# A hybrid decoder step on one core: the cached values of the second half are loaded from GpSimd's queue

## The chip, the cores and the metric

The kernel runs on one core of a Trainium2 chip. The metric is the device time of one execution in microseconds (us). The core's engines are named as the profile names them: PE (TensorE, matrix products), DVE (VectorE), ACT (ScalarE), POOL (GpSimd) and SP (SyncE, which here only issues transfers). Each engine works through its own instructions in order; engines are tied to each other by semaphores.

## The reference, cut to what matters

One layer of a decoder trunk is computed for two groups of requests that share the weights: a prompt of 512 tokens, and 8 sample requests of 4 tokens each with 1024 cached positions.

```python
def decoder_layer(x, c, lw, rel_bias, past):
    mod = (silu(c) @ w_ada + b_ada)                 # shift, scale, gate for 3 sub-layers
    h = x + 0.5 * mod[:, 0, 2] * swiglu(modulate(x, ...), w_ffn1_gu, w_ffn1_down)
    mix, state = token_mixer(modulate(h, ...), lw, rel_bias, past)
    h = h + mod[:, 1, 2] * mix
    h = h + 0.5 * mod[:, 2, 2] * swiglu(modulate(h, ...), w_ffn2_gu, w_ffn2_down)

def token_mixer(u, lw, rel_bias, past):
    q, kv_c, kv_s, kv_w, g_nsa, h_cv, b_cv, c_cv, g_merge = split_projection(u, lw['w_in'])
    # attention in three branches: compressed blocks, selected blocks, sliding window;
    # sample requests read cached rows: pages by a page table, and a window of 512
    o_nsa = nsa_prompt(...) or nsa_sample(..., cache_c, cache_s, win_buf, page_table, ...)
    y_cv, conv_new = short_conv(h_cv, b_cv, c_cv, lw['w_conv'], conv_buf)
    merged = g_merge[0] * (o_nsa @ w_nsa_out) + g_merge[1] * (y_cv @ w_conv_out)
    return merged @ w_out, ...
```

For the sample requests the selected and window branches need, for each request, 8 pages of 128 cached rows (the page's number stands in a table) and 4 tiles of window rows, once as keys for the scores and once as values for the output.

## The kernel before, in words

Every dense weight is loaded raw as a tile of 128 x up to 1024, split by ACT into a rounded high part (`wh`, L862) and by DVE into the low rest (`wl`, L1192), and multiplied on PE in three products (L1779, L2066). Raw tiles go through 4 buffers, split tiles through 2. A weight tile is called a unit and has a number: `U_WIN` (23 tiles of the input projection), `U_CO` (8 of the convolution's output), `U_MG` (16 of the merge gates), and so on. `load(u)` on SP waits until the low part of unit u - 4 is done, then issues the tile's transfer.

The sample attention is done in two halves of 4 requests (`hb` 0 and 1), in steps `s_step(hb, k)` that each engine places among the units of the projections: k = 0 to 3 are score products (compressed, window, two groups of pages), 4 and 5 the selection and the probabilities, 6 and 7 turn them, 8 is the product with the values (L1962, L1971), 9 turns its result. Half 1 begins at unit 20 of `U_WIN`; steps 0 to 5 stand by the last three units of it and the first units of `U_CO`, 6 and 7 by units `U_CO`+4 and +5. After the last unit of `U_CO`, PE does `fill(KD)`, which is unit `U_MG`+0 (L2066), then `s_step(1, 8)`, the first scores of the prompt's attention (L2080), and then fills of the next `U_MG` units between the prompt's attention jobs.

Keys and values of the cached rows pass through one buffer, `kv` (4 requests x 12 tiles of 128 x 128). It is filled four times: keys of half 0, values of half 0, keys of half 1, values of half 1. Each filling is 4 window transfers (256 KB, L667) and 32 page transfers (64 KB, L675), with the page numbers read into registers, 4 at a time (L672). All are issued by SP, in the order in which its program lists them among the weight loads; the values of half 1 follow a wait for `s_work`, which says that PE is done with the keys of half 1:

```python
                elif m == 6:
                    e.wait_ge(s_work, S_ITEMS + 4)
                    cached_window(1, 1)
                elif m == 7:
                    cached_pages(1, 1, 0)
```

The second group of pages stands behind the load of `U_MG`+0, and behind `U_MG`+2 come the two tables of position bias for the prompt's scores (`toep_g`, 1 MB each, L741). PE's step 8 waits for the three semaphores `kv_in` before its first product with cached values.

POOL in this stretch has only small work: it copies the convolution's state out after unit 22 of `U_WIN` (L832, L834), and then, in the loop over `n`, multiplies and adds the merge gate for each of 8 tiles (L814, L816) as ACT's gates (L1049) come; from the third gate on, ACT waits for POOL's sum two gates earlier (`mb_ready`).

Of the kernel before, what the change touches and what calls it, by code (L numbers as in the profile page):

```python
# [35 lines left out]
NPG = PAST // PAGE  # L36
NPHYS = 80
# [78 lines left out]
def build(nc, d):  # L116

    with ExitStack() as ctx:
# [3 lines left out]
        def sem(name):  # L122
            return ctx.enter_context(nc.semaphore(name))
# [289 lines left out]
        att_bias_in = sem("att_bias_in")  # L413
        toepg_in = sem("toepg_in")
        kv_in = [sem(f"kv_in{i}") for i in range(3)]
        v_used = sem("v_used")
        qb_ready = sem("qb_ready")
        s_work = sem("s_work")
# [127 lines left out]
        def _(sp_):  # L546
# [168 lines left out]
            for m in range(KD):  # L715
                load(U_CO + m, d["w_co"][m])
                if m == 1:
                    e.wait_ge(v_used, 1)
                    cached_window(1, 0)
                elif m in (2, 3):  # L720
                    cached_pages(1, 0, m - 2)
                elif m == 4:
                    e.wait_ge(conv_packed, 2)
                    e.dma_start(d["conv_s"].rearrange("p c b q -> p (c b q)"), conv_st[:, 0:CONV_S]).then_inc(out_done, 16)
                    e.dma_start(d["conv_p"].rearrange("p c j -> p (c j)"), conv_st[:, CONV_S:CONV_END]
                                ).then_inc(out_done, 16)
                elif m == 6:
                    e.wait_ge(s_work, S_ITEMS + 4)
                    cached_window(1, 1)
                elif m == 7:  # L730
                    cached_pages(1, 1, 0)
            for x in range(2 * KD):
                load(U_MG + x, d["w_in"][23 + x])
                if x >= KD:
                    e.dma_start(d["win_old"][x - KD], d["win_src"][x - KD]).then_inc(win_sent, 16)
                if x == 0:
                    cached_pages(1, 1, 1)
                elif x == 2:
                    e.wait_ge(unit_used, U_MG)
                    for g in range(2):  # L740
                        e.dma_start(toep_g[g][:, :, :], d["toep"][:, GQ * g:GQ * g + GQ, :]).then_inc(toepg_in, 16)  # L741
# [26 lines left out]

        @block.gpsimd
        def _(e):  # L770
            e.memset(csil[:, :, :], 0.0).then_inc(csil_zero, 1)
            e.memset(vec[:, V_END:V_PAD], 0.0).then_inc(pad_zero, 1)
            e.memset(ones[:, :], 1.0)

            def sum_squares(n):


                e.memset(ssq[:, :], 0.0).then_inc(ssq_ready, 1)
                if n == 0:
                    e.wait_ge(x_in[0], 16)  # L780
                    for k in range(4):
                        e.wait_ge(ssq_ready, 1 + k)
                        e.tensor_tensor(sq[:, :], h[:, k, :], h[:, k, :], ALU.mult).then_inc(sq_ready, 1 if k < 3 else 4)
                        e.wait_ge(sq_ready, 1 + k)
                        e.tensor_tensor(ssq[:, :], ssq[:, :], sq[:, :], ALU.add).then_inc(ssq_ready, 1 if k < 3 else 4)
                    return
                with e.Fori(0, KD - 1) as k:
                    if n:
                        e.wait_ge(h_ready, 8 * (n - 1) + 1 + k)
                    e.wait_ge(ssq_ready, 8 * n + 1 + k)  # L790
                    e.tensor_tensor(sq[:, :], h[:, bass.ds(k, 1), :].rearrange("p o t -> p (o t)"),  # L791
                                    h[:, bass.ds(k, 1), :].rearrange("p o t -> p (o t)"), ALU.mult).then_inc(sq_ready, 1)
                    e.wait_ge(sq_ready, 7 * n + 1 + k)
                    e.tensor_tensor(ssq[:, :], ssq[:, :], sq[:, :], ALU.add).then_inc(ssq_ready, 1)

            def modulate_samples(n):

                for k in range(KD):
                    c = 8 * n + k
                    t3 = work(k)[:, TP:T].rearrange("p (b q) -> p b q", b=NB)  # L800
                    s3 = smod[:, k % 4, :].rearrange("p (b q) -> p b q", b=NB)
                    gain = mods[:, 24 * n + 8 + k, 1:NMOD].unsqueeze(2).broadcast_to([P, NB, SQ])
                    shift = mods[:, 24 * n + k, 1:NMOD].unsqueeze(2).broadcast_to([P, NB, SQ])
                    e.wait_ge(nt_ready, c + 1)
                    e.tensor_tensor(s3, t3, gain, ALU.mult).then_inc(ns_part, 1)
                    e.wait_ge(ns_part, c + 1)
                    e.tensor_tensor(t3, s3, shift, ALU.add).then_inc(ns_mod, 1)

            for n in range(4):
                if n == 2:  # L810
                    for m in range(KD):
                        e.wait_ge(gate_free, m + 1)
                        e.wait_ge(psum_free, O_CO + m + 1)
                        e.tensor_tensor(sgB[:, m % 2, :], sgB[:, m % 2, :], mB(m), ALU.mult).then_inc(gated, 1)  # L814
                        e.wait_ge(gated, m + 1)
                        e.tensor_tensor(mB(m), mB(m), sgB[:, m % 2, :], ALU.add).then_inc(mb_ready, 1)  # L816
                    e.wait_ge(mb_ready, KD)
                    e.wait_ge(p_pv, TR0[-1])
                    e.memset(csil4[:, :, :], 0.0).then_inc(csil4_zero, 1)
                    for m in range(KD):  # L820
                        e.wait_ge(psum_free, O_NSA + m + 1)
                        e.tensor_tensor(work(m), work(m), mB(m), ALU.add).then_inc(m_ready, 1)
                if n > 0:
                    e.wait_ge(ssum_ready, n)
                sum_squares(n)
                if n < 2:
                    e.wait_ge(mods_ready, n + 1)
                if n < 3:
                    modulate_samples(n)
                if n == 1:  # L830
                    e.wait_ge(psum_free, O_WIN + 22)
                    e.tensor_copy(conv_st[:, 0:CONV_S].rearrange("p (c b q) -> p c b q", c=KC, b=NB),  # L832
                                  fulls[:, :, :, 2:2 + SQ]).then_inc(conv_packed, 1)
                    e.tensor_copy(conv_st[:, CONV_S:CONV_END].rearrange("p (c j) -> p c j", c=KC),  # L834
                                  fullp[:, :, TP:TP + 2]).then_inc(conv_packed, 1)


        @block.scalar
# [822 lines left out]
        def _(e):  # L1661
# [255 lines left out]
            def s_step(hb, k):  # L1917
# [29 lines left out]
                elif k in (6, 7):  # L1947
                    e.wait_ge(s_prob, 2 * hb + 2)
                    for q in (2 * (k - 6), 2 * (k - 6) + 1):
                        e.wait_ge(s_free, base + 5 + max(q - 1, 0))  # L1950
                        if q == 1:
                            e.wait_ge(gv_copied, 3)
                        for x in range(4 * q, min(4 * q + 4, 15)):
                            a, n = (P * x, P) if x < 8 else (S_WIN + P * (x - 8), P) if x < 12 else \
                                (PAST, TS) if x == 12 else (S_WIN + WIN, TS) if x == 13 else (S_CMP, NC)
                            ins = e.transpose(PS[0:n, turned_bank(q), P * (x % 4):P * (x % 4) + P], ss[:, a:a + n], ident)
                        ins.then_inc(s_work, 1)
                elif k == 8:
                    e.wait_ge(s_free, base + S_ITEMS)

                    for br in range(2):
                        mm(bank[:, 0:P], pT[0:TS, 12 + br, :], vn[0:TS, br, 4, :], start=(br == 0), stop=False,  # L1962
                           skip_group_check=True)
                    for x in range(3):
                        e.wait_ge(kv_in[x], KV_IN[x] * (2 * hb + 2))
                    for x in range(13):
                        for b in range(4):
                            rows = slice(32 * b, 32 * b + 32)
                            p_x, v_x = (pT[:, x, rows], kv[:, b, x, :]) if x < 12 else \
                                (pT[0:NC, 14, rows], vc[:, 4 * hb + b, :])  # L1970
                            ins = mm(PS[rows, S_BANK, 0:P], p_x, v_x, start=False, stop=(x == 12),  # L1971
                                     skip_group_check=True)
                    ins.then_inc(v_used, 1)
                elif k == 9:
                    e.wait_ge(s_sum, hb + 1)
                    e.transpose(bank[:, 0:P], sx[:, :], ident).then_inc(s_out, 1)
# [311 lines left out]
```

## Time and profile before

| | us |
|---|---|
| median of 3 runs | 1448.97 (1443.75 to 1449.43) |
| the profiled execution | 1449.46 |
| its span, first to last instruction | 1447.7 |
| PE busy in the span | 1390.2 |
| DVE busy | 537.5 |
| ACT busy | 411.0 |
| POOL busy | 122.7 |

Times within the trace count from the start of the span. The 1.8 us between the span and the execution's own time lie around the span. A busy time counts the engine's instructions without the issuing of transfers; the queue of an engine that issues is written with a q (SPq).

### The profile page before, as it was taken

The page shows a single profiled execution, that of the slowest core. Times are in us where ns is not written, and L with a number is a line of the kernel's source. Part 1 is how long each engine was busy: PE and PEld are TensorE (multiplying, and loading weights), DVE is VectorE, ACT ScalarE, POOL GpSimd, SP SyncE. Part 2 cuts the span into 40 slices and gives each one's busy share as a digit, 9 for nine tenths or more (in the row PEclk, how much of TensorE's full clock was granted, in tenths as well). Part 3 has the DMA queues.
Part 4 walks back from the last instruction along what each step waited for, and adds up shares of the span by engine and source line. Part 5 has one row for each costly group of instructions (what it writes and reads, how often), then busy time and mean ns, then how long its engine had stood idle before and what let it go on. Part 6 is the DMA issues. An engine that isn't in the chain of part 4 may idle for free.

```text
span 1447.7 us, 25953 instructions
## 1 busy us (share of the span) xinstructions
PE 1390.2 (96%) x10792; PEld 1286.3 (89%) x10792; DVE 537.5 (37%) x1089; ACT 411.0 (28%) x717; POOL 122.7 (8%) x136
## 2 busy tenths in 40 slices
PE   5899999999999999999999999999999999999996
PEld 1788888999999999999888787889899999999996
DVE  2442322233222125446445635554533333333233
ACT  2422222222111124222124555532522222221111
POOL 3100000000101001000002210033300000001110
PEclk9899999999999999999999999999999999999998
DMA  9447666326333223534354221072122222222331
GB/s 351 149 155 284 215 222 215 103 85 213 96 117 110 70 74 109 179 135 131 121 147 188 87 88 44 23 226 78 55 91 87 89 88 87 88 69 81 89 87 63
DMA packets 97546, 180.56 MB, mean 125 GB/s; under 512 B 13958, under 2 KB 47366, under 8 KB 96431
## 3 DMA queue, kind: packets, MB, share of 16 engines
q1 hardware_dynamic: 97454, 179.27, 38.1%
q8 instruction: 67, 1.10, 0.3%
q14 instruction: 25, 0.20, 0.0%
HBM read 173.11 MB, written 10.28 MB: 127 GB/s over the span
## 4 chain that ended last, share of the span: by engine, by line
PE 89%; SPq 4%; DVE 3%; DMA 2%; issue 1%; ACT 1%; POOL 0%; DVEq 0%; POOLq 0%; ACTq 0%
PE PS L1779 64%; PE PS L2066 7%; PE PS L1703 4%; PE PS L1794 3%; PE PS L2080 2%; PE PS L1743 2%; PE PS L2092 2%; SPq L675 2%; PE PS L2108 2%; DMA ada<-in_w_ada 1%; SPq L569 1%; PE PS L1971 1%; PE PS L2004 0%; PE PS L1760 0%; DVE wl L1192 0%
## 5 line engine op out<-in xcount | busy, mean ns | idle before, releaser
L862 ACT ACTIVATE wh<-raw 128x1024 fp32r<-128x1024 f32 (+2 forms) x211 | 199.8, 947 | 795.1 <-PE PS L1779 759.9
L1192 DVE TENSOR_TENSOR wl<-raw,wh 128x1024 fp32r<-128x1024 f32 (+2 forms) x211 | 236.2, 1119 | 508.7 <-ACT wh L862 508.2
L1779 PE MATMUL PS<-uh,wh 128*128 128x272 f32 x1680 | 352.5, 291 | 3.1 <-ACT sg L943 1.9
L1779 PE MATMUL PS<-uh,wl 128*128 128x272 f32 x1680 | 347.5, 288 | 0.0
L1779 PE MATMUL PS<-ul,wh 128*128 128x272 f32 x1680 | 346.4, 288 | 0.0
L1779 PEld LDWEIGHTS PS<-uh,wh 128*128 128x128 f32 x1680 | 263.6, 188 | 27.3 <-issue 22.4
L1779 PEld LDWEIGHTS PS<-ul,wh 128*128 128x128 f32 x1680 | 264.0, 189 | 0.0
L1779 PEld LDWEIGHTS PS<-uh,wl 128*128 128x128 f32 x1680 | 262.3, 189 | 0.0
L1779 PE MATMUL PS<-hh,wh 128*128 128x272 f32 x704 | 147.2, 290 | 1.8 <-DVE tmp L1307 0.9
L1779 PE MATMUL PS<-hh,wl 128*128 128x272 f32 x704 | 145.7, 288 | 0.0
L1779 PE MATMUL PS<-hl,wh 128*128 128x272 f32 x704 | 145.2, 288 | 0.0
L1779 PEld LDWEIGHTS PS<-hh,wh 128*128 128x128 f32 x704 | 111.1, 188 | 2.8 <-DVE tmp L1307 1.1
L1779 PEld LDWEIGHTS PS<-hl,wh 128*128 128x128 f32 x704 | 110.6, 188 | 0.0
L1779 PEld LDWEIGHTS PS<-hh,wl 128*128 128x128 f32 x704 | 109.9, 189 | 0.0
L791 POOL TENSOR_TENSOR sq<-h 128x544 f32 x21 | 23.4, 1116 | 839.7 <-DVE h L1262 839.7
L1703 PE MATMUL PS<-ch,w 128*128 128x256 f32 x256 | 58.7, 387 | 0.0
L2066 PE MATMUL PS<-uh,wh 128*128 128x272 f32 x256 | 56.3, 301 | 0.0
L1703 PEld LDWEIGHTS PS<-ch,w 128*128 128x128 f32 x256 | 48.7, 193 | 6.7
L2066 PE MATMUL PS<-ul,wh 128*128 128x272 f32 x256 | 53.2, 289 | 0.0
L2066 PE MATMUL PS<-uh,wl 128*128 128x272 f32 x256 | 53.1, 289 | 0.0
L1307 DVE TENSOR_TENSOR tmp<-sg,PS 128x544 f32<-128x544 f32 x22 | 15.9, 721 | 94.0 <-PE PS L1779 92.8
L1057 ACT ACTIVATE sp<-sp,stp 128x128 f32<-128x128 f32 (+7 forms) x96 | 44.7, 470 | 14.4 <-DVE stp L1583 14.3
(269 smaller groups left out, 1449.5 us busy)
## 6 DMA issues: line engine op xcount, KB each, us to landing
raw<-in_w_gu SPq DMA_DIRECT2D x88, 512.0 KB, 3.5
ada<-in_w_ada SPq DMA_DIRECT2D x32, 1024.0 KB, 5.6
raw<-in_w_in SPq DMA_DIRECT2D x39, 512.0 KB, 4.1
raw<-in_w_dn SPq DMA_DIRECT2D x32, 384.0 KB, 3.1
raw<-in_w_dn SPq DMA_DIRECT2D x32, 320.0 KB, 3.0
ch<-in_cmp_pages SPq DMA_DIRECT2D x64, 128.0 KB, 2.3
kv<-in_sel_pages SPq DMA_DIRECT2D x128, 64.0 KB, 1.9
kv<-in_win_tiles SPq DMA_DIRECT2D x16, 256.0 KB, 4.2
```

What stands on the lines that cost most here:

```text
L675: e.dma_start(kv[:, b, 4 * part + j, :], d["sel_pages"][v][bass.ds(r, 1)].rearrange("o p n -> (o p) n")).then_inc(kv_in[1 + part], 16)
L862: e.activation(wh[:, u % SPLITS, 0:n, :], raw[:, u % RAWS, 0:n, :], ACT.Copy).then_inc(hi_ready, 1)
L1057: e.activation(sp[j % 3][:, r, 0:n], sp[j % 3][:, r, 0:n], ACT.Exp, bias=stp[:, j % 3, 0, r:r + 1], accum_out=stp[:, j % 3, 1, r:r + 1]).t ...
L1192: e.tensor_tensor(wl[:, u % SPLITS, 0:n, :], raw[:, u % RAWS, 0:n, :], f(wh[:, u % SPLITS, 0:n, :]), ALU.subtract).then_inc(lo_ready, 1)
L1703: ins = mm(PS[:, 4 + p % 2, 1 - m:257 - m].rearrange("p (g j n) -> p g j n", g=2, n=8), w1[:, c, 8 * m + lp, :], cache_rows(t)[:, :, lp, c ...
L1743: ins = mm(PS[32 * q:32 * q + 32, ada_bank(g), 0:n], cond[:, k, :], w, start=(k == 0), stop=(k == KD - 1), skip_group_check=True)
L1779: ins = mm(o[:, a, :], w[:, u % SPLITS, k, :], x[:, k0 + k, HT * a:HT * a + HT], start=(first and k == 0 and w is wh and x is xh), stop=(l ...
L1794: ins = mm(o[:, a, :], w[:, (u + v) % SPLITS, k, :], x[:, k, HT * a:HT * a + HT], start=(k == 0 and w is wh and x is xh), stop=(k == nk - ...
L2066: ins = mm(o[:, a, :], w[:, (U_MG + x) % SPLITS, k, :], u[:, k, HT * a:HT * a + HT], start=(k == 0 and w is wh and u is uh2), stop=(k == K ...
L2080: mm(score_psum(j, s), qT[rows, r, P * i:P * i + P], keys, start=True, stop=True).then_inc(p_scores, 1)
L2092: ins = e.transpose(PS[0:n, TURN_BANK[tr % 2], P * s:P * s + P], sp[j % 3][:, s, P * kt:P * kt + n], ident)
L2108: ins = mm(PS[64 * g:64 * g + 64, PV_BANK, 2 * P * rp:2 * P * rp + 2 * P].rearrange("p (b q) -> p b q", b=2), v, prob[:, g], start=(br == ...
```

## The change

The 36 transfers of the values of half 1 are taken out of SP's program and issued by POOL, behind its copies of the convolution's state and ahead of its gate products, with the same wait for `s_work`. They count on semaphores of their own, `kv1_in`, and step 8 waits for these in half 1. POOL reads the page table into its own registers. Everything else stays on SP: raw weights, keys, the values of half 0, the bias tables.

```diff
+        kv1_in = [sem(f"kv1_in{i}") for i in range(3)]
...
-                elif m == 6:
-                    e.wait_ge(s_work, S_ITEMS + 4)
-                    cached_window(1, 1)
-                elif m == 7:
-                    cached_pages(1, 1, 0)
             for x in range(2 * KD):
                 load(U_MG + x, d["w_in"][23 + x])
                 if x >= KD:
                     e.dma_start(d["win_old"][x - KD], d["win_src"][x - KD]).then_inc(win_sent, 16)
-                if x == 0:
-                    cached_pages(1, 1, 1)
-                elif x == 2:
+                if x == 2:
                     e.wait_ge(unit_used, U_MG)
...
         @block.gpsimd
         def _(e):
+            value_regs = [e.alloc_register(f"value_page{j}") for j in range(4)]
...
                     e.tensor_copy(conv_st[:, CONV_S:CONV_END].rearrange("p (c j) -> p c j", c=KC),
                                   fullp[:, :, TP:TP + 2]).then_inc(conv_packed, 1)
+                    e.wait_ge(ptab_in, 16)
+                    e.wait_ge(s_work, S_ITEMS + 4)
+                    for b in range(4):
+                        e.dma_start(kv[:, b, NPG:NPG + 4, :], d["win_tiles"][1, 4 + b]).then_inc(kv1_in[0], 16)
+                    for part in range(2):
+                        for b in range(4):
+                            j0 = (4 + b) * NPG + 4 * part
+                            e.load(value_regs, ptab[0:1, j0:j0 + 4])
+                            for j in range(4):
+                                r = e.snap(value_regs[j], min_val=0, max_val=NPHYS - 1)
+                                e.dma_start(kv[:, b, 4 * part + j, :],
+                                            d["sel_pages"][1][bass.ds(r, 1)].rearrange("o p n -> (o p) n")
+                                            ).then_inc(kv1_in[1 + part], 16)
...
                     for x in range(3):
-                        e.wait_ge(kv_in[x], KV_IN[x] * (2 * hb + 2))
+                        if hb:
+                            e.wait_ge(kv1_in[x], KV_IN[x])
+                        else:
+                            e.wait_ge(kv_in[x], KV_IN[x] * 2)
```

## Rows read from the trace of the kernel before

**Rows 1.** The page: busy us, share of the span, instructions of each engine.
```profile
PE 1390.2 (96%) x10792; PEld 1286.3 (89%) x10792; DVE 537.5 (37%) x1089; ACT 411.0 (28%) x717; POOL 122.7 (8%) x136
```

**Rows 2.** PE's waits, 560 to 850 us: us in total, times, longest.
```profile
PE PS L1779 <- DVE wl L1192: 3.7, 2, 2.4
PE PS L1971 <- DMA kv<-in_sel_pages: 3.5, 1, 3.5
PE PS L2092 <- DVE sp L1599: 3.0, 2, 2.4
...
```

**Rows 3.** PE's timeline: start, duration, instructions, idle time before them.
```profile
688.24 5.35 PE L1971 MATMUL PS<-kv,pT 128*32 128x128 f32 x96 [3.45 <-DMA kv<-in_sel_pages]
...
729.16 1.07 PE L1940 MATMUL PS<-kv,qb 128*32 128x512 f32 x8
...
762.09 2.83 PE L1971 MATMUL PS<-kv,pT 128*32 128x128 f32 x96
...
765.75 0.52 PE L2066 MATMUL PS<-uh,wh 128*128 128x272 f32 x2
...
776.24 1.02 PE L2092 MATMUL PS<-cst,sp 128*7 128x128 f32 x4 [2.37 <-DVE sp L1599]
```

**Rows 4.** SP's queue on the timeline, 665 to 800 us: start, us, issues.
```profile
731.86 1.85 SPq L667 DMA_DIRECT2D kv<-in_win_tiles  x4
...
737.79 9.88 SPq L675 DMA_DIRECT2D kv<-in_sel_pages  x16
...
748.67 9.61 SPq L675 DMA_DIRECT2D kv<-in_sel_pages  x16
758.34 0.90 SPq L608 DMA_DIRECT2D raw<-in_w_in  x2
759.28 0.90 SPq L741 DMA_DIRECT2D toep_g<-scr_toep  x2
```

**Rows 5.** The page: transfers by line, KB each, us from issue to landing.
```profile
kv<-in_sel_pages SPq DMA_DIRECT2D x128, 64.0 KB, 1.9
```

**Rows 6.** Timelines of ACT and of DVE, 741 to 800 us.
```profile
762.39 1.06 ACT L862 ACTIVATE wh<-raw 128x1024 fp32r<-128x1024 f32 x1 [8.72 <-DMA raw<-in_w_in]
...
785.94 0.63 ACT L1049 ACTIVATE sgB<-PS 128x544 f32<-128x544 f32 x1 [2.42 <-PE PS L2066]
...
763.49 1.22 DVE L1192 TENSOR_TENSOR wl<-raw,wh 128x1024 fp32r<-128x1024 f32 x1 [7.19 <-ACT wh L862]
769.82 0.17 DVE L1579 CUSTOM_DVE_ANT_0 sp<-PS,toep_g 128x7 f32<-128x7 f32 x1 [5.11 <-DMA toep_g<-scr_toep]
...
770.29 0.17 DVE L1583 TENSOR_SCALAR stp<-stp 128x4 f32<-128x4 f32 x1
...
772.77 0.17 DVE L1579 CUSTOM_DVE_ANT_0 sp<-PS,toep_g 128x7 f32<-128x7 f32 x1 [0.34 <-PE PS L2080]
...
773.23 1.02 DVE L1583 TENSOR_SCALAR stp<-stp 128x4 f32<-128x4 f32 x1
```

**Rows 7.** Windows: busy time of each engine, then granted clock, DMA share, GB/s.
```profile
688.20:693.50 5.30, 5.26 (x96) 4.92 (x96) 0.81 (x2) 0.00 (x0) 0.00 (x0) 0.50 0.50 182
...
776.90:779.30 2.40, 2.40 (x13) 2.40 (x12) 2.26 (x14) 1.10 (x4) 0.00 (x0) 0.55 0.23 51
...
730.00:762.00 32.00, 28.66 (x217) 28.07 (x213) 16.28 (x33) 6.73 (x12) 0.00 (x0) 0.95 0.54 161
```

**Rows 8.** POOL's timeline from 600 us, and one of its groups by line.
```profile
714.35 0.19 POOL L834 COPY conv_st<-fullp 128x8 f32<-128x8 f32 x1
764.05 1.86 POOL L814 TENSOR_TENSOR sgB<-sgB,mB_first 128x544 f32<-128x544 f32 x1 [49.51 <-ACT sgB L1049]
765.99 1.36 POOL L816 TENSOR_TENSOR mB_first<-mB_first,sgB 128x544 f32<-128x544 f32 x1
772.89 1.34 POOL L814 TENSOR_TENSOR sgB<-sgB,mB_first 128x544 f32<-128x544 f32 x1 [5.54 <-ACT sgB L1049]
...
L791 POOL TENSOR_TENSOR sq<-h 128x544 f32 x21 | 23.4, 1116 | 839.7 <-DVE h L1262 839.7
```

## The prediction, made before the changed kernel was run

> **What bounds the kernel now.** I read the page first: PE is busy 96% of the span [rows 1], so a change in loading pays only where PE stands still. The second view is the list of PE's waits from 560 to 850 us, the stretch with the cached attention and the merge gates. Its longest are few: 3.7 us for weight parts from DVE, 3.5 us for one page of cached values, 3.0 us for probabilities [rows 2]. The third view, PE's timeline, places them [rows 3]. The 3.45 us wait for a page is in the first half, before the value product at 688.24, which the diff leaves on SP. The second half's value product, 762.09, has no idle time before it. So the transfers that are moved cost PE nothing today.
>
> SP's timeline says how close that is [rows 4]. The four window loads go out from 731.86, 16 page loads from 737.79 (9.88 us, so 0.62 us for one with its share of table reads), 16 more from 748.67 to 758.28. A page lands 1.9 us after its issue [rows 5], so the last at about 760.2, and PE asks at 762.09: 1.9 us spare.
>
> **What is removed from SP.** 4 window issues (1.85 us), 32 page issues with their table reads (9.88 and 9.61 us), and the wait for the score products. The raw weights behind them go out earlier: U_MG+0 was issued between the two groups of pages, U_MG+1 and U_MG+2 at 758.34, the two bias tables at 759.28 [rows 4]. Who is late because of these? ACT stood 8.72 us for U_MG+1 and split it at 762.39; DVE had its low part at 763.49 plus 1.22, that is 764.71 [rows 6]. PE wants it at 765.75 [rows 3], 1.04 us later. DVE stood 5.11 us for the bias tables until 769.82 [rows 6]. But the wait of PE that comes next, 2.37 us before 776.24 [rows 3], is for probabilities whose chain on DVE also needs the second round of scores (they follow PE's fill of 765.75 and are read at 772.77 [rows 6]), so earlier tables alone don't shorten it. I therefore take 0 us for SP's relief. Its bound: all of the 2.37 us and the slow clock behind it (granted 0.55 for the 2.4 us from 776.9 [rows 7], 1.1 us lost), together 3.5 us gained, 0.24%. A loss on SP has no place: it only loses instructions.
>
> **What is added on POOL.** Two waits, 8 table reads and 36 DMA issues. The first wait (page table) has been met since the start. The second is met when the second group of page scores ends, 729.16 plus 1.07, so 730.23 [rows 3]; POOL has been idle since 714.35 plus 0.19 [rows 8], so nothing is queued behind its wait but the gate products, the first of which ran at 764.05 when ACT's gate was there. SP came to the same point only at 731.86, so POOL starts 1.6 us sooner.
>
> The trace of before has no DMA issued by POOL, so its pace is bounded by rows. From below: SP's 0.62 us a page and 0.46 us a window load (1.85 for 4 [rows 4]); 32 and 4 of these end at 730.23 + 21.7 = 751.9, landed at 753.8, 8 us ahead of PE: 0 us. From above: as if POOL could begin a page only when the last had landed, 1.9 us each [rows 5], 68.4 us for 36; the last lands at 730.23 + 68.4 + 1.9 = 800.5, a stall of 38.4 us. Between them I take 1.1 us. That is the geometric mean of the two ends (1.09), and about what POOL takes for one of its own passes over 128 partitions, 1.12 us [rows 8]; it is a choice, not a measurement. The table reads are inside it, as in SP's 0.62.
>
> The Trainium skill, "DMA: Bandwidth & Descriptors", section "Specifications", gives about 1 us to the first byte for a DMA from GpSimd and 0.6 us from sync. If the pace stood in that ratio, 0.62 would become 1.03 us, and by this estimate the sum would be 9.6 us instead of the 12.1 below; no row here shows a GpSimd DMA.
>
> **The sum.** 36 issues at 1.1 are 39.6 us: POOL is done at 769.8, the last page lands at 771.7. PE arrives at 762.09, so it stalls 9.6 us, where it stood 0 before. A stall of this kind has a second price that the first half shows: after the 3.45 us wait the granted clock was 0.50 from 688.2 to 693.5 [rows 7], the 1.2 GHz level, and the same 96 products took 5.35 us instead of 2.83 [rows 3]. That is 2.5 us more. 9.6 + 2.5 = 12.1 us. PE's order is fixed and it takes its work in that order, so all that stands behind the value product moves by as much, and no later wait is long enough to give it back: the 2.37 us wait before 776.24 hangs on scores that PE computes after the stall.
>
> The profiled execution took 1449.46 us (span 1447.7), 0.5 us over the median 1448.97. 1449.46 + 12.1 gives 1461.5 us, 0.8% more.
>
> What POOL's lateness does not touch: the gate products. POOL would start them at 769.8 instead of 764.05, and the first pair took 1.86 + 1.36 us [rows 8], so mb_ready comes at 773.0; the first to wait for it is ACT's third gate, 785.94 before [rows 6]. The cover is 12.9 us, and the stall moves that gate back too.
>
> **The rivals.**
>
> *Hidden anyway (not slower).* POOL issues fast enough. The point from which this decides: 762.09 - 1.9 - 730.23 = 29.96 us for 36 issues, 0.83 us each. Below that PE never stands, and the time is 1449.5, or down to 1446 with the bound above. Between 0.83 and 0.96 us the loss is there but under 0.5% (7.2 us: 4.7 of stall, 2.5 of clock; (29.96 + 4.7) / 36). For it: SP needs only 0.62, and a small copy on POOL lasts 0.19 us (714.35 [rows 8]). Against it: no row shows POOL issuing anything, and its work over 128 partitions takes 1.1 to 1.9 us.
>
> *POOL and DVE get in each other's way (slower still).* At 773.23 DVE's small TENSOR_SCALAR took 1.02 us, against 0.17 at 770.29 [rows 6], while POOL ran a gate product from 772.89 to 774.23 [rows 8]. If POOL's issues met the same and made no progress while DVE was busy, 16.28 us of the 32 from 730 to 762 [rows 7], POOL would be done at 786.1 and the last page landed at 788.0: a stall of 25.9 and 2.5 of clock, 28.4 us, 1477.9. Against it: only part of DVE's instructions show the effect, and DVE too is idle half of the time and through most of the stall.
> The Trainium skill, "SBUF — State Buffer", section "Who interferes with whom", speaks against this change by the same rule: GpSimd writes the descriptors of its DMAs through the port pair that it shares with VectorE, and is kept out while VectorE holds the pair. By that rule the trace agrees that the two engines delay each other (1.02 against 0.17 us), but it can't show it for descriptors.
>
> *SP's relief pays more than I see (faster).* The earlier weights would have to save PE over 7.2 us. Of PE's three longest from 560 to 850 us [rows 2] only the 3.0 us for probabilities lie behind the moved transfers. I see no room.
>
> *The move does nothing for SP.* If SP waits for free raw buffers in place of issuing, its next loads go out hardly earlier. That is so in part (each load waits for DVE to be done with the buffer's last weights), and the price is the 0 us that I took.
>
> **How the numbers follow.** About 0.5% is what a measurement of this kernel can tell from no change. POOL between 0.96 and 1.4 us an issue, the forecast: 0.45, giving 1457 to 1472. Slower than that, by the lock or by a longer issue: 0.17, around 1478. Hidden, or a loss under 0.5%: 0.35, 1446 to 1456. Faster by over 0.5%: 0.03. So slower 0.62, same 0.35, faster 0.03. The range goes from 1446 (hidden, with the whole bound of gain) to 1478 (the lock's price, or 1.55 us an issue); outside are the upper half of the slow case, the fast one, and some scatter at the low end. The likeliest case alone is 1457 to 1472.
>
> **What would show it.** In the profile after: 36 DMA issues on POOL's queue from about 730.3, at 1.1 us each, ending near 770; SP free of them, with U_MG+0, +1 and +2 all issued before 750, each when DVE has done the low part four units earlier; the value product of the second half some 9 us late, with a wait for a page of cached values before it, and a granted clock near 0.5 behind it; POOL's first gate product about 770. If the issues take under 0.83 us there is no wait and I am wrong in the pace alone. If the wait is there but the total is not longer, the step that fails is that nothing later gives time back. If the issues come in bursts that avoid DVE's instructions, the lock is right.

## The result: 1% slower

The changed kernel takes 1461.61 us, median of 4 runs (1460.12 to 1464.43), against 1447.41 us for the kernel before in the same comparison: a ratio of 1.0104, 95% interval 1.0087 to 1.0122. The forecast was 1461.5 us.

The page of the changed kernel lists a new queue beside SP's (packets, MB, share of 16 engines):

```profile
q1 hardware_dynamic: 92270, 176.12, 37.1%
q0 software_dynamic: 1344, 3.15, 0.7%
```

Its list of transfers says what goes over it (KB each, us from issue to landing):

```profile
kv<-in_sel_pages POOLq DMA_DIRECT2D x32, 64.0 KB, 2.4
kv<-in_win_tiles POOLq DMA_DIRECT2D x4, 256.0 KB, 3.9
```

A page issued by POOL lands after 2.4 us in the median, where SP's took 1.9 [rows 5]. PE's timeline of the changed kernel, around the value product of the second half (start, duration, instructions, idle time before them):

```profile
758.31 0.71 PE L1970 MATMUL PS<-vn,pT 32*128 32x128 f32 x4
770.26 4.92 PE L1982 MATMUL PS<-kv,pT 128*32 128x128 f32 x96 [11.24 <-DMA kv<-in_sel_pages]
...
776.01 0.52 PE L2077 MATMUL PS<-uh,wh 128*128 128x272 f32 x2
...
786.49 1.02 PE L2103 MATMUL PS<-cst,sp 128*7 128x128 f32 x4 [2.37 <-DVE sp L1607]
```

The product now waits 11.24 us for a page, and then takes 4.92 us where it took 2.83 [rows 3]: 2.09 us more, at a granted clock of 0.55, near the 1.2 GHz level (first row of the windows below). Together that is 13.3 us. From the start of step 8 (758.31, and 761.46 in the kernel before) to the next fill it is 17.70 us against 4.29, 13.4 more, so the stretch is accounted for. What follows repeats the kernel before: the wait of 2.37 us for probabilities is there again, and the two traces take 10.48 and 10.49 us from the fill to it [rows 3]. Nothing is given back. (The spans differ by 11.6 us: this execution was 3 us ahead when it came to this place, and lost 1.3 us behind it, 1.05 of them at once: the stretch from that wait's end to PE's next product with probabilities took 5.88 us, 786.49 to 792.37, where it took 4.83 before, at a granted clock of 0.56 in place of 0.71.)

POOL's timeline shows where the 11.24 us come from. Each row is a run of issues without a pause; the bracket is the idle time before it.

```profile
727.84 2.30 POOL L834 DMA_DIRECT2D kv<-in_win_tiles  x4 [16.37 <-PE PS L1948]
730.41 1.74 POOL L841 DMA_DIRECT2D kv<-in_sel_pages  x3 [0.27 <-issue]
734.39 0.54 POOL L841 DMA_DIRECT2D kv<-in_sel_pages  x1 [2.24 <-issue]
735.35 1.88 POOL L841 DMA_DIRECT2D kv<-in_sel_pages  x3 [0.42 <-issue]
739.32 0.53 POOL L841 DMA_DIRECT2D kv<-in_sel_pages  x1 [2.09 <-issue]
740.29 2.33 POOL L841 DMA_DIRECT2D kv<-in_sel_pages  x4 [0.44 <-issue]
743.03 1.13 POOL L841 DMA_DIRECT2D kv<-in_sel_pages  x2 [0.41 <-issue]
748.05 1.16 POOL L841 DMA_DIRECT2D kv<-in_sel_pages  x2 [3.88 <-issue]
...
753.12 1.15 POOL L841 DMA_DIRECT2D kv<-in_sel_pages  x2 [0.22 <-issue]
760.58 0.53 POOL L841 DMA_DIRECT2D kv<-in_sel_pages  x1 [6.31 <-issue]
...
767.53 1.17 POOL L841 DMA_DIRECT2D kv<-in_sel_pages  x2 [2.10 <-issue]
768.71 1.34 POOL L809 TENSOR_TENSOR sgB<-sgB,mB_first 128x544 f32<-128x544 f32 x1
```

From 727.84 to 768.70 are 40.9 us for 36 issues, 1.13 us each, almost the 1.1 of the prediction. But no issue takes 1.1 us. One takes 0.53 us in the median and 0.71 at most; a pause of some 0.4 us comes with each table read; and five long pauses, 2.24, 2.09, 3.88, 6.31 and 2.10, make 16.6 us. Without these POOL would have been done at 752.1.

The windows of the changed kernel (busy time of PE, PE's weight loads, DVE, ACT, POOL, then granted clock, DMA share, GB/s) show the slow clock behind the stall (first row) and the longest pause (second row). POOL's issues, unlike SP's, count as its busy time in them. In the longest pause DVE is busy for 0.50 of 6.30 us, so DVE does not hold POOL up there. The transfers run at 395 GB/s.

```profile
770.20:775.10 4.90, 4.84 (x96) 4.68 (x96) 0.00 (x0) 0.00 (x0) 1.27 (x1) 0.55 0.01 3
...
754.30:760.60 6.30, 4.72 (x37) 4.38 (x35) 0.50 (x1) 1.57 (x2) 0.02 (x1) 1.00 0.98 395
```

What runs there are loads that SP, freed of the pages, issued earlier: the bias tables at 752.42, which went out at 759.28 before [rows 4], and behind them three raw weights at 753.26, 753.74 and 754.93 (the first three of the x5 below). The three raw weights from 737.21 are not among them: between 746 and 752 the transfers had fallen to 49 to 82 GB/s.

```profile
737.21 6.28 SPq L609 DMA_DIRECT2D raw<-in_w_in  x3
752.42 0.80 SPq L735 DMA_DIRECT2D toep_g<-scr_toep  x2
753.26 35.05 SPq L609 DMA_DIRECT2D raw<-in_w_in  x5
```

**The theory to test.** The kernel reserves 1024 bytes of each partition for the descriptors of POOL's transfers (`dynamic_dma_scratch_size`, the last lines of the file). The first long pause comes after 7 issues: the scratch is full and POOL waits until something has landed, and SP's early loads make that landing late. The rivals: DVE keeps POOL out, or each issue has a cost of its own.

The Trainium skill, "DMA: Bandwidth & Descriptors", sections "Terms" and "The descriptor swizzle", gives 16 bytes to a descriptor and, for one transfer of 1 MiB to 128 partitions, 9 write descriptors per engine. If the smaller transfers here (64 and 256 KB) need as many, then by an estimate from these figures 1024 bytes are 64 places and hold 7 transfers, 512 bytes hold 3 and 2048 hold 14. The trace agrees with the 7, and E3 below with the 3; E1 below got to 18, not 14.

### The profile page after: what moved, and what is told of

The parts are those of the page before. It is cut to its first block, busy times and chain, and to the rows that moved or that the text cites. A ratio compares the mean times of both kernels' runs of the same rounds, so it can differ in the third digit from the quotient of the medians.

```text
span 1459.3 us, 25956 instructions
## 1 busy us (share of the span) xinstructions
PE 1389.6 (95%) x10792; PEld 1288.0 (88%) x10792; DVE 538.3 (37%) x1089; ACT 411.1 (28%) x717; POOL 141.7 (10%) x172
## 4 chain that ended last, share of the span: by engine, by line
PE 89%; issue 3%; SPq 3%; DVE 2%; DMA 1%; ACT 1%; POOL 0%; POOLq 0%; DVEq 0%; ACTq 0%
PE PS L1787 65%; PE PS L2077 6%; PE PS L1711 4%; PE PS L1802 3%; PE PS L2091 2%; PE PS L1751 2%; PE PS L2103 2%; PE PS L2119 2%; DMA ada<-in_w_ada 1%; SPq L676 1%; SPq L570 1%; PE PS L1982 1%; PE PS L2015 0%; PE PS L1768 0%; PE PS L1948 0%
## 5 line engine op out<-in xcount | busy, mean ns | idle before, releaser
L1587 DVE CUSTOM_DVE_ANT_0 sp<-PS,toep_g 128x128 f32<-128x128 f32 (+7 forms) x96 | 32.3, 384 | 48.8 <-PE PS L2091 48.8
```

Source lines behind the costliest of these rows:

```text
L1587: e.tensor_tensor_reduce(sp[j % 3][:, s, 0:n], score_psum(j, s), toep_g[g][:, r, toep_cols(i, br)], 1.0, -3e38, ALU.add, ALU.max, stp[:, j ...
```

## The experiments

**E1 and E2, the scratch doubled, and its control.** To make room, the two halves of `qb` (query tiles) were placed in the space of `smod` and `sx`, which are free then; the tiles are filled by 18 instead of 9 instructions on DVE. E2 has this move alone.

```diff
+        qb_1 = sb(sq1, "qb_1", [P, 4, NH, SQ])
...
+        qb_0 = sb(sq0, "qb_0", [P, 4, NH, SQ])
...
-                     dynamic_dma_scratch_size=1024)
+                     dynamic_dma_scratch_size=2048)
```

> The changed kernel with 2048 in place of 1024 bytes of descriptor scratch for DMAs that POOL issues; two small query tiles moved into other tiles' space to make room, at the price of 9 more small instructions on DVE. Theory (the scratch is full): 7 issues fill it, so POOL stops for 16.6 us in all in five long gaps. With twice the room 14 fit, the long gaps go, POOL issues 36 in about 24 us (0.57 each, 0.42 for a table read after every 4), done near 752, no wait before the second half's value product, about 1448 us. Rival (POOL kept out by DVE, or any cost that each issue has): the gaps stay, about 1461 us. Second rival (SP's large transfers hold POOL's up): the gaps before 743 go, the one of 6.3 us beside the bias tables stays, about 1455 us.

> The control for the larger scratch: the same two tiles moved, scratch left at 1024 bytes. Both theories: as the changed kernel, 1461 us, same gaps; anything else would be the price of the moved tiles.

E2 measured 1461.09 us, ratio to before 1.0088 (1.0073 to 1.0102), with the changed kernel's pauses: the move costs nothing. E1 measured 1456.07 us, ratio 1.0052 (1.0038 to 1.0065). POOL's timeline in E1, and PE's value product:

```profile
730.84 2.30 POOL L839 DMA_DIRECT2D kv<-in_win_tiles  x4 [16.36 <-PE PS L1955]
733.41 2.34 POOL L846 DMA_DIRECT2D kv<-in_sel_pages  x4 [0.27 <-issue]
736.16 2.33 POOL L846 DMA_DIRECT2D kv<-in_sel_pages  x4 [0.42 <-issue]
738.91 2.55 POOL L846 DMA_DIRECT2D kv<-in_sel_pages  x4 [0.42 <-issue]
741.88 1.13 POOL L846 DMA_DIRECT2D kv<-in_sel_pages  x2 [0.41 <-issue]
745.16 1.16 POOL L846 DMA_DIRECT2D kv<-in_sel_pages  x2 [2.15 <-issue]
...
755.12 1.15 POOL L846 DMA_DIRECT2D kv<-in_sel_pages  x2 [0.57 <-issue]
761.91 1.16 POOL L846 DMA_DIRECT2D kv<-in_sel_pages  x2 [5.64 <-issue]
...
767.81 4.69 PE L1989 MATMUL PS<-kv,pT 128*32 128x128 f32 x96 [5.61 <-DMA kv<-in_sel_pages]
```

The first long pause moved from behind the 7th issue to behind the 18th, and two pauses are left of five. But the last pause, 5.64 us beside the tables, stayed, and PE still stood 5.61 us. The 1448 us of my theory was wrong; the second rival's 1455 was right. Scratch alone explains less than half of the loss.

**E3, the scratch halved.** `dynamic_dma_scratch_size=512`, nothing else.

> The changed kernel with 512 bytes of descriptor scratch. Theory (scratch full): only 3 issues fit, each further one waits for an earlier to land, 1.5 to 2.2 us each, POOL done between 782 and 807 and a stall of 25 to 50 us: 1476 to 1503 us. Rivals (DVE keeps POOL out, or a fixed cost of each issue): as the changed kernel, 1461 us.

E3 measured 1475.21 us, ratio 1.0189 (1.0174 to 1.0204), just under the theory's 1476. The first long pause comes behind the third issue, and PE stands 26.09 us:

```profile
727.73 1.77 POOL L834 DMA_DIRECT2D kv<-in_win_tiles  x3 [16.38 <-PE PS L1948]
733.13 0.55 POOL L834 DMA_DIRECT2D kv<-in_win_tiles  x1 [3.63 <-issue]
...
782.66 0.55 POOL L841 DMA_DIRECT2D kv<-in_sel_pages  x1 [2.04 <-issue]
...
784.88 4.32 PE L1982 MATMUL PS<-kv,pT 128*32 128x128 f32 x96 [26.09 <-DMA kv<-in_sel_pages]
```

With 512, 1024 and 2048 bytes, 3, 7 and 18 issues go out before the first long pause. That rules out a fixed cost of an issue, and DVE, as what sets where POOL first stops.

**E4, the tables late.** The scratch stays at 1024 bytes.

```diff
                     e.wait_ge(unit_used, U_MG)
+                    e.wait_ge(kv1_in[2], KV_IN[2])
                     for g in range(2):
                         e.dma_start(toep_g[g][:, :, :], ...)
```

> The changed kernel, but SP issues the two bias tables (1 MB each) only when the last page has landed. Theory (scratch full, and the landing that frees it is slowed by SP's transfers): the 6.3 us gap shrinks to some 2 us, the stall of PE from 11.2 to about 7 us; the tables then come about 775, and DVE's first addition of the bias waits for them, which gives 2 to 4 us back: 1458 to 1461 us. Rival (the gaps have nothing to do with other transfers): the gap of 6.3 us stays, and the late tables make it 1463 to 1468 us.

E4 measured 1456.25 us, ratio 1.0052 (1.0037 to 1.0067). The 6.31 us pause is 1.86 us; below it SP's queue and PE's value product:

```profile
756.45 1.15 POOL L842 DMA_DIRECT2D kv<-in_sel_pages  x2 [0.21 <-issue]
759.45 0.54 POOL L842 DMA_DIRECT2D kv<-in_sel_pages  x1 [1.86 <-issue]
...
768.89 0.80 SPq L736 DMA_DIRECT2D toep_g<-scr_toep  x2
769.73 28.80 SPq L609 DMA_DIRECT2D raw<-in_w_in  x6
...
768.96 4.70 PE L1983 MATMUL PS<-kv,pT 128*32 128x128 f32 x96 [6.32 <-DMA kv<-in_sel_pages]
```

PE stood 6.32 us in place of 11.24, and the late tables cost nothing in return, against the theory's 2 to 4 us: PE's other waits are those of the changed kernel. So the second cause is SP's own relief, which put 2 MB of tables, and the weights behind them, beside pages that were urgent. E4 doesn't part the two: SP works in its program's order, so the raw weights behind the tables wait too (769.73 in place of 753.26).

**E9, both causes taken away.** E1 and E4 together.

> Both suspected causes taken away at once: 2048 bytes of descriptor scratch, and the bias tables issued by SP only when the last page has landed. Theory (POOL's own issues cost 0.57 us each and are fast enough; the loss was a full scratch, freed late because of the tables' traffic): no gap over 2.2 us, POOL done near 757, last page landed near 759.5, PE waits 0 to 1 us for it; the tables land about 766 and cost nothing: 1447 to 1450 us. Rival (something else in POOL's issuing is slow, the two gains do not add): a stall of 4 us or more stays, 1454 us or more.

E9 measured 1448.51 us, ratio 1.0007 (0.9998 to 1.0016): the loss is gone. The end of its POOL timeline:

```profile
752.48 1.15 POOL L847 DMA_DIRECT2D kv<-in_sel_pages  x2 [0.57 <-issue]
755.83 1.16 POOL L847 DMA_DIRECT2D kv<-in_sel_pages  x2 [2.20 <-issue]
760.72 1.35 POOL L815 TENSOR_TENSOR sgB<-sgB,mB_first 128x544 f32<-128x544 f32 x1 [3.74 <-ACT sgB L1063]
```

And PE's timeline in E9:

```profile
759.91 0.71 PE L1978 MATMUL PS<-vn,pT 32*128 32x128 f32 x4
760.54 2.83 PE L1990 MATMUL PS<-kv,pT 128*32 128x128 f32 x96
```

36 issues take 29.0 us, 0.80 each, and the product runs at once. DVE stood 10.90 us for the tables in this kernel (at 767.30), and PE's next wait was still 2.36 us.

**E5, the transfers left out.** The kernel before without the 36 loads and with the wait counts adapted.

> The kernel before without the loads of the second half's values: neither SP nor POOL issues them, and the product takes what is in the buffer. It leaves out 36 transfers; it shows the most that freeing SP can give. Theory (SP's issues were hidden): as before, 1447 us, at most 3.5 us less. Rival (SP's queue cost time): 1440 us or less.

E5 measured 1446.04 us, ratio 0.9993 (0.9983 to 1.0003). Freeing SP of these loads gives nothing that is clear of the noise.

**E6, 20 issues instead of 36.** POOL keeps the windows and the first group of pages; the second group is issued by SP behind `U_MG`+0, as before, on `kv1_in[2]`.

> The changed kernel, but the second group of 16 pages goes back to SP, where it stood; POOL keeps the windows and 16 pages. Theory (the number of issues behind the small scratch): POOL is done with its 20 near 750, they land before PE comes at about 759, no stall, 1447 us as the kernel before. Rival (any issue from POOL is late, or slows the others): half of the loss stays, 1454 us.

E6 measured 1447.94 us, ratio 1.0002 (0.9991 to 1.0013). POOL had the same first pauses and was done at 750.9; PE did not wait:

```profile
761.21 2.83 PE L1991 MATMUL PS<-kv,pT 128*32 128x128 f32 x96
```

**E7 and E8, the wait that is there.** PE does wait for cached values in the first half [rows 2, 3]. E7 lets SP issue the first page group ahead of the raw load whose buffer it waits for; E8 gives the second page group to POOL (16 issues behind a wait for `s_work`, ahead of the convolution's copies). Both are edits of the kernel before. E7:

```diff
             for n in range(23):
+                if n == 20:
+                    cached_pages(0, 1, 0)
                 load(U_WIN + n, d["w_in"][WIN_BLOCK[n]])
...
-                elif n in (20, 21):
-                    cached_pages(0, 1, n - 20)
+                elif n == 20:
+                    cached_pages(0, 1, 1)
```

> The kernel before with one step moved: SP issues the first page group of the first half's values ahead of the raw load that waits for a buffer, and the second group right behind that load. Theory (the only wait of PE for cached values is in the first half, 3.45 us and 2.5 us of slow clock): both go, about 1441 us, faster than both kernels. Rival (PE meets the next late thing, raw weights now issued 2 us later or a chain on DVE): 1445 to 1448 us.

> The kernel before with the other transfer moved: POOL issues the second page group of the first half's values (16 pages), where PE does wait, and SP keeps everything of the second half. Theory (moving an issue pays where its landing is awaited): POOL starts at about 651, is done by 672 even at 1.3 us each, the wait of 3.45 us and the slow clock behind it go, about 1441 us. Rival (POOL's issues slow DVE or SP): 1447 us or more.

E7 measured 1442.46 us, ratio 0.9968 (0.9957 to 0.9979), and E8 1441.83 us, ratio 0.9964 (0.9950 to 0.9977): both faster than both kernels. In E7 SP's two groups start at 655.04 and 666.11, and PE's product has no wait and full speed. SP's queue on the timeline of E7:

```profile
655.04 10.07 SPq L675 DMA_DIRECT2D kv<-in_sel_pages  x16
665.16 0.42 SPq L608 DMA_DIRECT2D raw<-in_w_in  x1
666.11 9.68 SPq L675 DMA_DIRECT2D kv<-in_sel_pages  x16
```

PE's timeline of E7, and the same product in E8:

```profile
683.43 2.83 PE L1973 MATMUL PS<-kv,pT 128*32 128x128 f32 x96
...
683.14 2.83 PE L1986 MATMUL PS<-kv,pT 128*32 128x128 f32 x96
```

The gains, 4.7 and 5.3 us, are a little under the 6 us forecast. POOL's 16 pages in E8 had two long pauses of their own, behind the 7th and the 14th issue (4.58 and 3.94 us), and were done at 670.2, 13 us before PE asked.

## Why the prediction was right, and where a step of it was not

- *The removed issues were hidden.* Right. "0 us for SP's relief" is E5 (0.9993).
- *"A loss on SP has no place: it only loses instructions."* This step failed. SP's later loads went out sooner and slowed the landing of POOL's pages: E4 sends the tables, and the weights behind them, out only after the last page, and takes 1456.25 us against the changed kernel's 1461.61 (ratios to before 1.0052 and 1.0104).
- *The pace of POOL, 1.1 us an issue.* The average was right, 1.13, its composition was not. An issue takes 0.53 us in the median and with its share of the table reads about 0.67 (40.9 us without the 16.6 of long pauses, over 36), under the point of 0.83 from which no loss was forecast. The rest is a scratch that is full after 7 transfers and is freed late. Left to itself (E9) POOL needs 0.80 and the rival "hidden anyway" holds. The forecast's number thus came from a mean of two bounds that happened to lie near a sum of two causes that it did not name.
- *The total, 1461.5 forecast and 1461.61 measured.* That these are 0.1 us apart is luck once more. The forecast set 12.1 us on the profiled 1449.46; the loss was 14.2 us, from a median of 1447.41. The loss came out 2 us larger than forecast, the start 2 us lower.
- *Stall and slow clock.* Right in kind: 11.24 us of stall for 9.6, 2.09 of slow clock for 2.5, 13.3 for 12.1. Counted from the end of PE's score products, PE asks 31.9 us later in both traces; POOL began 0.7 us after that end (forecast 0), issued for 40.9 us (39.6), and the last page let PE go 1.6 us after (1.9).
- *Nothing later gives time back.* Right: the 2.37 us wait recurs, and the same length of time lies between the fill and it.
- *Gate products covered.* Right: POOL's first ran at 768.71, and no wait of ACT or PE appeared for it.
- *POOL and DVE in each other's way.* Not seen as a price. The slowest page issue took 0.69 us against a median of 0.53, DVE was almost idle in the longest pause, and the size of the scratch moves the pauses.

What stays open: when the scratch is freed. The pauses behind the 18th and the 34th issue are there with 1024 and with 2048 bytes, and 34 - 18 is 16; the runs don't say whether POOL waits for one transfer, for several, or for room at the scratch's end. Nor was it tried whether SP's three raw loads from 737.21 lengthen the 3.88 us pause; the transfers had fallen to 76 GB/s over its last 2 us, so traffic alone does not account for all of it. In the 6.31 us pause the tables and the weights behind them were not tried apart.

## What to carry to other kernels

Look first for whether anyone waits for the transfer: 16 transfers given to POOL paid 5 us where PE stood for a landing (E8), 36 cost 14 us where it did not, and 20 there cost nothing (E6). An engine that issues transfers may have room for only a few of them, as POOL had here; count how many go out before the first long pause, and see which other queue's traffic lies in the pauses. Freeing a queue moves its later loads forward, so ask what they will run into.

## What the runs showed of the hardware that was not expected

- An issue from POOL is short: 0.53 us in the median for 64 KB over 128 partitions, with no long start for the first (0.7 us from the end of PE's score products, 727.17, to 727.84). With its share of a table read a page takes about SP's pace: 0.69 us (four and a read from 761.55 to 764.30) against 0.62.
- The room for descriptors bounds how many transfers POOL can issue before it stops: 3, 7 and 18 issues before the first long pause at 512, 1024 and 2048 bytes.
- POOL stands longer at a full scratch while another queue keeps the transfer engines busy: 6.31 us at 395 GB/s, against 1.86 us at 69 GB/s when the tables and the weights behind them were out of the way (E4).
